# Dividing attention's product with the values by the row sums, and transposing it; seven convolution taps moved into attention

**Trace summary.** One profiled execution on the slowest core, in us unless ns is written; L12 is line 12 of the kernel. 1 busy time (PEld: TensorE's weight loads), 2 busy tenths in 40 slices (PEclk: granted clock), 3 DMA queues, 4 the chain that ended last, 5 costly groups with the idle time before them and its releaser, 6 DMA issues. The chain is left out here.

```text
span 3376.9 us, 43719 instructions
## 1 busy us (share of the span) xinstructions
PE 3248.2 (96%) x15504; PEld 2610.4 (77%) x15504; DVE 2703.5 (80%) x2480; ACT 1785.0 (53%) x1913; POOL 685.7 (20%) x550
## 2 busy tenths in 40 slices
PE   7999997999999999999799999999998999999998
PEld 4859884888888785897578888878777878888786
DVE  6988887888888798888789888876744498888677
ACT  4254534888888524544378888863333353434223
POOL 0213100111111021320011111104553033233232
PEclk9999998999999999999799999999999999999999
DMA  5120067999999412005499999952110434444853
GB/s 199 38 96 14 30 214 282 400 398 390 399 390 400 157 50 86 21 9 193 177 383 394 400 393 397 389 224 100 47 38 13 152 110 156 137 166 149 363 237 137
DMA packets 143519, 703.09 MB, mean 208 GB/s; under 512 B 19376, under 2 KB 28080, under 8 KB 90672
## 3 DMA queue, kind: packets, MB, share of 16 engines
q1 hardware_dynamic: 132240, 664.65, 51.3%
q0 software_dynamic: 8928, 32.51, 3.6%
q10 hardware_dynamic: 2240, 4.46, 0.3%
HBM read 608.75 MB, written 85.46 MB: 206 GB/s over the span
## 5 line engine op out<-in xcount | busy, mean ns | idle before, releaser
L2216 DVE TENSOR_TENSOR ex_lo_layer<-mix_layer,ex_hi_layer 128x2048 fp32r<-128x2048 f32 x128 | 291.6, 2289 | 22.9 <-ACT ex_hi_layer L2150 21.2
L2216 DVE TENSOR_TENSOR ex_lo<-mix,ex_hi 128x2048 fp32r<-128x2048 f32 x128 | 291.7, 2290 | 22.4 <-ACT ex_hi L2150 21.1
L2150 ACT CAST ex_hi_layer<-mix_layer 128x2048 fp32r<-128x2048 f32 x126 | 240.7, 1911 | 64.9 <-PE psum L2070 50.9
L2150 ACT CAST ex_hi<-mix 128x2048 fp32r<-128x2048 f32 x126 | 240.9, 1912 | 52.0 <-PE psum L2070 50.7
L3172 PE MATMUL psum<-ff_rest,w_hi 128*128 128x512 f32 x776 | 241.2, 392 | 10.0 <-DVE ff_ev L3450 5.7
L2068 PE MATMUL psum<-ex_hi_layer,xe_hi_layer 128*128 128x512 f32 x512 | 201.5, 394 | 1.0 <-DVE xe_lo_layer L2221 1.0
L2068 PE MATMUL psum<-ex_hi,xe_hi 128*128 128x512 f32 x512 | 200.8, 392 | 1.0 <-DVE xe_lo L2221 1.0
L2070 PE MATMUL psum<-ex_hi_layer,xe_lo_layer 128*128 128x512 f32 x512 | 199.9, 390 | 0.0
L2069 PE MATMUL psum<-ex_lo_layer,xe_hi_layer 128*128 128x512 f32 x512 | 199.8, 390 | 0.0
L2070 PE MATMUL psum<-ex_hi,xe_lo 128*128 128x512 f32 x512 | 199.4, 389 | 0.0
L2069 PE MATMUL psum<-ex_lo,xe_hi 128*128 128x512 f32 x512 | 199.2, 389 | 0.0
(11 more groups left out here) (775 smaller groups left out, 8854.3 us busy)
## 6 DMA issues: line engine op xcount, KB each, us to landing
mix<-w_experts_dram SPq DMA_DIRECT2D x128, 1024.0 KB, 7.7
mix_layer<-w_experts_dram SPq DMA_DIRECT2D x128, 1024.0 KB, 7.1
first_w<-w_experts_dram SPq DMA_DIRECT2D x64, 1024.0 KB, 8.2
hid_rows<-x SPq DMA_DIRECT2D x71, 512.0 KB, 3.7
ex_raw<-w_experts_dram SPq DMA_DIRECT2D x32, 1024.0 KB, 7.7
ex_raw_layer<-w_experts_dram SPq DMA_DIRECT2D x32, 1024.0 KB, 7.8
first_w<-w_in_dram SPq DMA_DIRECT2D x42, 512.0 KB, 3.3
ff_rest<-hid_rows SPq DMA_DIRECT2D x13, 1536.0 KB, 13.2
```

Of the source, the lines that this page charges most:

```text
L2150: act.copy(hi[j % PARTS][:], raw[j % RAW][:]).then_inc(w_hi, 1)
L2216: dve.tensor_tensor(lo[j % PARTS][:], raw[j % RAW][:], hi[j % PARTS][:].bitcast(F32), ALU.subtract).then_inc(w_lo, 1)
```

**Timings so far.**

| what | value |
| --- | --- |
| time, median of 3 (lowest to highest) | 3376.51 us (3371.82 to 3377.65) |
| span of the profiled execution | 3376.9 us |
| TensorE busy (page) | 3248.2 us, 96% |
| VectorE busy | 2703.5 us, 80% |
| ScalarE busy | 1785.0 us, 53% |
| GpSimd busy | 685.7 us, 20% |
| layer 1, 270 to 280 us (in attend): TensorE, VectorE, ScalarE busy | 10.00, 8.81, 4.86 us |
| layer 1, 210 to 220 us (in heads): TensorE, VectorE, ScalarE busy | 9.97, 7.15, 7.70 us |

**Task.**

```python
SEQ = 1024; N_ATTN_HEADS = 4; QK_HEAD_DIM = 192; V_HEAD_DIM = 128; Q_BLOCK = 128
CONV_CH = 512; CONV_WIDTH = 31

def attend(q_blk):                       # one block of 128 queries, 8 blocks, 4 heads
    s = jnp.einsum('bhqd,bhkd->bhqk', q_blk, kt) * scale
    p = jax.nn.softmax(s, axis=-1)
    return jnp.einsum('bhqk,bhkd->bhqd', p, vt)

def conv_group(u, conv_w, conv_b, conv_norm_g, conv_norm_b):
    a, g = u[..., :CONV_CH], u[..., CONV_CH:]
    y = a * jax.nn.sigmoid(g)
    y = lax.conv_general_dilated(y, conv_w, padding=[(15, 15)], feature_group_count=CONV_CH)
    return jax.nn.silu(layer_norm(y + conv_b, conv_norm_g, conv_norm_b))

mix = concatenate([attn_out, conv_out]) @ w_out     # (1024, 1024) x (1024, 1024)
```

**Modification.** The probabilities stay unnormalised: the VectorE instruction that multiplied them (128x1024) by the inverse of the row sums is gone, and transposes wait for the exponentials alone. The matmul with the values has its operands exchanged, so that its result has the queries on the partitions. ScalarE copies that result to SBUF scaled by the inverse sums, TensorE transposes it (one more transpose for each head), and ScalarE copies it into `mix`. The SBUF space for it is part of `zero_row`, which GpSimd clears again at the end of the block. Seven taps of tile 2 in each layer leave `heads` (its places had 3, 5, 0, 1, 1 taps and have 3, 0, 0, 0, 0) and go to `attend`, where the three later heads of every block but the last have one each.

```diff
-HEADS_TAPS = (3, 5, 0, 1, 1)
-ATTEND_MORE = 2
+HEADS_TAPS = (3, 0, 0, 0, 0)
+ATTEND_MORE = 3
...
-                inv_sum = sb("inv_sum", [P, 2], F32, ctx)
+                inv_sum = sb("inv_sum", [P, HEADS], F32, ctx)
+                by_query = zero_row[:, 0:2 * P].rearrange("p (b m) -> p b m", b=2)
+                zeroed = sem("at_zeroed")
...
+                        for b in range(2):
+                            pool.wait_ge(out_turned[b], 2 * TB)
+                        pool.memset(zero_row[:, 0:2 * P], 0.0).then_inc(zeroed, 1)
+                        pool.wait_ge(zeroed, 1)
...
-                            pe.wait_ge(probs_done, g + 1)
+                            pe.wait_ge(exp_done, g + 1)
...
-                                mm = pe.matmul(psum[:, 6 + slot, 0:P], v[:, k, h * VD:(h + 1) * VD], probs_t[:, slot, k, :],
+                                mm = pe.matmul(psum[:, 6 + slot, 0:P], probs_t[:, slot, k, :], v[:, k, h * VD:(h + 1) * VD],
                                                start=k == 0, stop=k == TB - 1)
                             mm.then_inc(pv_done[slot], 1)
+
+                        def turn_output(h, blk):
+                            slot = h % 2
+                            pe.wait_ge(out_scaled[slot], 2 * blk + h // 2 + 1)
+                            pe.transpose(psum[:, 6 + slot, P:2 * P], by_query[:, slot, :], ident).then_inc(out_turned[slot], 1)
 
                         with pe.Fori(0, last_blk) as blk:
                             for h in range(HEADS):
                                 g = HEADS * blk + h
                                 turn_probs(h % 2, g)
                                 scores((h + 2) % HEADS, h % 2, blk + (h + 2) // HEADS)
+                                if h:
+                                    turn_output(h - 1, blk)
                                 outputs(h, h % 2, g, blk)
+                            turn_output(HEADS - 1, blk)
                         g = HEADS * last_blk
                         for h in range(2):
                             turn_probs(h, g + h)
                             scores(h + 2, h, last_blk)
+                            if h:
+                                turn_output(h - 1, last_blk)
                             outputs(h, h, g + h, last_blk)
                         turn_probs(0, g + 2)
+                        turn_output(1, last_blk)
                         pe.wait_ge(row_added, CT - 1)
                         for half in range(2):
                             mm = pe.matmul(bank(2 * mean_slot + half), ones, row_total[:, half_of(half)], start=True, stop=True)
...
                         turn_probs(1, g + 3, last_turn)
                         for h in range(2, HEADS):
                             outputs(h, h % 2, g + h, last_blk)
-                        keep_busy(pe, 4, 4)
+                        keep_busy(pe, 4, 1)
+                        for h in range(2, HEADS):
+                            turn_output(h, last_blk)
+                        keep_busy(pe, 4, 3)
 
...
-                        def output(h, slot, blk):
+                        def scale_output(h, g, blk):
+                            slot = h % 2
                             act.wait_ge(pv_done[slot], 2 * blk + h // 2 + 2)
-                            act.copy(mix[:, h, block_of(blk)], psum[:, 6 + slot, 0:P]).then_inc(out_copied[slot], 1)
+                            act.wait_ge(inv_done, g + 1)
+                            act.activation(by_query[:, slot, :], psum[:, 6 + slot, 0:P], ACT.Copy,
+                                           scale=inv_sum[:, h:h + 1]).then_inc(out_scaled[slot], 1)
+
+                        def output(h, blk):
+                            slot = h % 2
+                            act.wait_ge(out_turned[slot], 2 * blk + h // 2 + 1)
+                            act.copy(mix[:, h, block_of(blk)], psum[:, 6 + slot, P:2 * P]).then_inc(out_copied[slot], 1)
 
                         with act.Fori(0, last_blk) as blk:
                             for h in range(HEADS):
                                 g = HEADS * blk + h
                                 copies(h, h % 2, g, blk)
                                 exps((h + 2) % HEADS, h % 2, g + 2, bass.ds(blk if h < 2 else blk + 1, 1))
-                                output(h, h % 2, blk)
+                                if h:
+                                    output(h - 1, blk)
+                                scale_output(h, g, blk)
+                            output(HEADS - 1, blk)
                         g = HEADS * last_blk
                         for h in range(2):
                             copies(h, h, g + h, last_blk)
                             exps(h + 2, h, g + h + 2, slice(last_blk, TB))
-                            output(h, h, last_blk)
+                            if h:
+                                output(h - 1, last_blk)
+                            scale_output(h, g + h, last_blk)
                         copies(2, 0, g + 2, last_blk)
+                        output(1, last_blk)
                         copies(3, 1, g + 3, last_blk, last_turn)
                         for h in range(2, HEADS):
-                            output(h, h % 2, last_blk)
+                            scale_output(h, g + h, last_blk)
+                        for h in range(2, HEADS):
+                            output(h, last_blk)
 
...
-                        def normalise(slot, g):
+                        def invert(h, g):
                             dve.wait_ge(exp_done, g + 1)
-                            dve.reciprocal(inv_sum[:, slot:slot + 1], row_sum[:, slot:slot + 1]).then_inc(inv_done, 1)
-                            dve.wait_ge(inv_done, g + 1)
-                            dve.tensor_scalar(probs[:, slot, :], probs[:, slot, :], inv_sum[:, slot:slot + 1], None,
-                                              ALU.mult).then_inc(probs_done, 1)
+                            dve.reciprocal(inv_sum[:, h:h + 1], row_sum[:, h % 2:h % 2 + 1]).then_inc(inv_done, 1)
 
...
-                                normalise(1 - slot, g + 1)
-                                if h % 2:
-                                    more_tap(blk, h // 2)
+                                invert((h + 1) % HEADS, g + 1)
+                                if h:
+                                    more_tap(blk, h - 1)
```

More of the change, by code:

```diff
@@ L1184, in attend @@
                 row_sum = sb("row_sum", [P, 2], F32, ctx)
-                inv_sum = sb("inv_sum", [P, 2], F32, ctx)
+                inv_sum = sb("inv_sum", [P, HEADS], F32, ctx)
+                by_query = zero_row[:, 0:2 * P].rearrange("p (b m) -> p b m", b=2)
+                zeroed = sem("at_zeroed")
                 taps = sb("taps", [P, HEADS + ATTEND_MORE], F32, ctx)
-                names = ("scores_done", "maxes", "neg_done", "exp_done", "inv_done", "probs_done", "conv_step", "taps_in",
+                names = ("scores_done", "maxes", "neg_done", "exp_done", "inv_done", "conv_step", "taps_in",
                          "more_step", "row_added", "means", "centred", "next_in")
-                (scores_done, maxes, neg_done, exp_done, inv_done, probs_done, conv_step, taps_in, more_step, row_added, means,
+                (scores_done, maxes, neg_done, exp_done, inv_done, conv_step, taps_in, more_step, row_added, means,
                  centred, next_in) = [sem("at_" + n) for n in names]
@@ L1199, in attend @@
                 out_copied = [sem(f"at_out_copied{b}") for b in range(2)]
+                out_scaled = [sem(f"at_out_scaled{b}") for b in range(2)]
+                out_turned = [sem(f"at_out_turned{b}") for b in range(2)]
                 n_conv = HEADS
@@ L1396, in _ @@
                         maxima(1, 1, 1, slice(0, 1))
-                        normalise(0, 0)
+                        invert(0, 0)
                         with dve.Fori(0, last_blk) as blk:
@@ L1410, in _ @@
                         conv_tap(last_blk, 0)
-                        normalise(1, g + 1)
+                        invert(1, g + 1)
                         dve.wait_ge(more_step, ATTEND_MORE * last_blk + 1)
@@ L1416, in _ @@
                         conv_tap(last_blk, 2)
-                        normalise(0, g + 2)
+                        invert(2, g + 2)
                         add_row(2)
@@ L1421, in _ @@
                         add_row(CT - 1)
-                        normalise(1, g + 3)
+                        invert(3, g + 3)
                         dve.wait_ge(means, 1)
```

**Estimate beforehand.** The prediction took TensorE to bound the kernel where the change acts, in attend. Transposes 7.7 us plus waits 28.7 us, less 2 x (0.3 + 0.4 - 0.4), made +35.8 us: 3412 us, range 3402 to 3420.

**Outcome.** Slower: a run takes 1.4% more time than it did.

| what | before | after |
| --- | --- | --- |
| time, median (lowest to highest), 4 runs each | 3376.47 us (3371.82 to 3377.65) | 3426.36 us (3423.34 to 3427.45) |
| span of the profiled execution | 3376.9 us | 3423.8 us |
| TensorE busy | 3248.2 us | 3272.8 us |
| VectorE busy | 2703.5 us | 2651.8 us |
| ScalarE busy | 1785.0 us | 1804.9 us |

The changed kernel takes 1.0144 times as long as the one before (95% interval 1.0132 to 1.0157): 49.9 us slower.

A forecast was written before the change was run, and what follows sets the result against it.

The forecast's parts named there:

- the stall would vanish: Strongest opposing case, attend: scaling before the exponential, or TensorE slack, leaves transposes' 7 us, about 3383 us; chance within 0.2%: 0.04.
- TensorE waits about 2.05 us: Loop's fourth head in attend: its transpose waits for ScalarE's scaling, queued after exponential and copy, until near 272.45 us.
- 14 waits: Fourth head's transpose in attend's loop: seven loop turns in two layers make +28.7 us.
- the transposes: Attend: one TensorE transpose more for each head, put at 0.12 us; 64 heads of both layers make +7.7 us.
- The exchanged operands: Attend's matmul with the values: exchanged operands keep its size, so they cost nothing.
- the relief of VectorE: Attend's VectorE work is hidden behind TensorE, so little comes back from lightening it.
- Five of the seven taps: In heads: these five end while VectorE still waited 0.96 us for TensorE, so they were free.
- heads gave back: In heads: the two other taps taken out save 0.3 us a layer.
- the idle time ahead of the first transposes: Attend's start: the first transposes no longer wait 0.40 us for normalised probabilities.
- The end: Attend's end: head 1's new transpose takes back part of 1.50 us TensorE idle time; final transposes add 0.4 us.

**Why the prediction was wrong.**

**The main cause of the 49.9 us is one transpose in the wrong place.** In the loop over query blocks TensorE transposes the fourth head's output right behind the product that makes it, and ahead of the next block's work. ScalarE must scale that product first, and had just begun an exponential. TensorE is the engine that bounds attend, and it stood idle for 1.83 us and then 0.43 us more (0.17 us at the loop's last turn), 14 times. With that transpose moved to the next block and everything else of the change kept, the kernel took 3383.74 us instead of 3426.36, against 3375.43 before: 42.6 us are that one place, and about 8 us the rest of the change.

**Right: which way, and where.** The prediction of 3412 us took most of its loss from this wait, and said that it comes from the scaling being queued behind the exponential. With the scaling put ahead of the exponential the wait fell from 1.83 to 0.65 us and the time to 3398.82 us. The prediction held that in this order the stall would vanish and leave about 3383 us; that was too much, as 0.65 and 0.43 us of idle time stayed in each turn.

**Wrong: the sum, +35.8 us against +49.9, and the range, which ended at 3420.** The step that failed is the price of one loop turn's wait, "TensorE waits about 2.05 us", taken as the whole price: 14 waits were put at 28.7 us, and the place of the transpose measured 42.6 us. Two things were missing:

- *The clock.* The waits were counted as if TensorE went on at full speed after them. The sum has no term for it. In the trace the granted clock fell to 0.50 behind four of seven waits in each layer, and the head that followed took 6.5 instead of 4.93 us: 8 x 1.57 = 12.6 us. With four dummy matmuls in the idle time, and the fourth heads as long as ever, these heads took 4.91 to 4.93 us and the kernel 3414.52 us, 11.8 us less. This alone is most of what the prediction lacked.
- *The end of the loop turn.* Behind the late transpose TensorE issued nothing for another 0.43 us. The profile calls it "issue". The idle time ahead of the transpose was 1.83 us, a little under the 2.05 forecast; the two are 2.26 us in twelve of the 14 turns and 2.00 us in the last turn of each layer, together some 2.4 us more than forecast.

**Right but a little small: the transposes.** Forecast at 0.12 us each, 7.7 us for 64. A head with one takes 5.08 instead of 4.94 us, 0.14 us, so about 9 us. The kernel with the transpose moved, 8.3 us above the one before, bears it out. The exchanged operands cost nothing that shows: a head without a new transpose in it and at full clock takes 4.91 to 4.93 us, before 4.94.

**Right: the relief of VectorE gives almost nothing back.** 51.7 us of its work went (2703.5 to 2651.8 us busy) and the kernel got slower. Five of the seven taps that left heads had filled a wait: there VectorE now idles 7.43 instead of 0.96 us. With the seven taps put back the kernel took 3428.48 us, which is not to be told from 3426.36. Of the terms that were to come back in a layer, two are right: heads gave back 0.25 us where 0.3 was forecast (in the first layer, from the moment when VectorE's wait there ends to TensorE's last dummy matmuls before attend's first transposes, 44.34 instead of 44.59 us), and the idle time ahead of the first transposes 0.4 us as forecast. The end was forecast 0.4 us longer and came out 0.17 us shorter. Attend's first transposes stood 1.00 us earlier, but 0.38 us of this were there before heads began to differ. In the runs with the taps out of heads, whose kernels are the same up to attend, these transposes began anywhere from 251.42 to 254.61 us, so their absolute position says nothing.

**What to carry to other kernels.**

When a step is added to a software pipeline, look for the one place where the producer and the consumer stand next to each other: here three of four new transposes stand behind the next head's eight transposes and its scores, which leaves ScalarE the time to scale, and cost 0.14 us each. The fourth, at the loop's end, has nothing between it and its product, and cost 2.4 us, without the clock. Price a wait on the bounding engine with everything that hangs on it: what stands ahead in the other engine's queue, what the loop's end can no longer hide, and, on TensorE, the clock of the work that follows. To see which part is the clock, fill the idle time with dummy matmuls that are no longer than the wait, and check their duration in a trace first.

**What the runs showed of the hardware that was not expected.**

- Idle time of 1.83 us and 0.43 us around one short transpose was enough for the granted clock to fall to 0.50, but only in four of seven turns of the same loop. With 0.65 us and 0.43 us it fell in none, and with 0.30 and 0.41 us in none. In the changed kernel it was the second, third, fifth and sixth turn in both layers; with the seven taps put back, five turns of seven in each layer and not the same five. The last turn, with 0.17 us behind the transpose instead of 0.43, was never among them. What picks the turns is open, and so is which of the two idle times is needed.
- The 0.43 us behind the late transpose appears where TensorE had just waited for ScalarE and the loop turned: also after a wait of only 0.30 us. It is 0.17 us where the loop is left for the code behind it (the seventh fourth head, 7.29 us), and about none where eight dummy matmuls kept TensorE busy until long after the scaling. So it looks like the cost of the loop's turn, hidden as long as TensorE has work queued; that reading was argued from these rows and not tested by itself.
- One `keep_busy` matmul of 128x256 in float32 is two records and about 0.4 us, not one of 0.2.
